# Layer 1: embedding projections inside the second layer norm, router and transposes by tiles of x, gate tiles on two pairs of banks

## What was changed

In layer 1 the eight projections of p are formed in the order 6, 7, 0, 1, 2, 3, 4, 5 and copied out of PSUM by ScalarE to a buffer of their own in SBUF: four inside the norm, one behind the transposes, three behind the first three gate tiles. Their weights come by two transfers of GpSimd's queue, as in layer 0, and not with the gate weights. The router's products go by tiles of x, with the transposes of the first three blocks of tokens between them. Gate tiles alternate between pairs 0 and 1. VectorE multiplies the sigmoid by the stored projection instead of by PSUM.

```diff
-        proj_out = ph[:, 0:KC * T].rearrange("p (k t) -> p k t", k=KC)
+        proj_out = [ph[:, at_:at_ + KC * T].rearrange("p (k t) -> p k t", k=KC) for at_ in (0, 7616)]
+        AUX = 12
...
-                    load(n + m, 1280 if l else 1024, io["w_ple_t"][l, m, :, 0:1280 if l else 1024])
+                    load(n + m, 1024, io["w_ple_t"][l, m, :, 0:1024])
...
-                if l == 0:
-                    pool.dma_start(ring[:, 0:6, 1088:1344], io["w_ple_t"][0, 0:6, :, 1024:1280].rearrange("m p c -> p m c")).then_inc(proj_w_in, 16)
+                pool.dma_start(ring[:, 0:6, 1088:1344], io["w_ple_t"][l, 0:6, :, 1024:1280].rearrange("m p c -> p m c")).then_inc(proj_w_in, 16)
...
-                if l == 0:
-                    pool.dma_start(proj_w67, io["w_ple_t"][0, 6:8, :, 1024:1280].rearrange("m p c -> p m c")).then_inc(proj_w_in, 16)
+                pool.dma_start(proj_w67, io["w_ple_t"][l, 6:8, :, 1024:1280].rearrange("m p c -> p m c")).then_inc(proj_w_in, 16)
...
                 def projection(i):
 
                     m = PROJ_ORDER[i]
-                    p = pair[3 - i % 2]
+                    p = pair[2 if l and i > 3 else 3 - i % 2]
                     if i == 0:
-                        pe.wait_ge(p_natural, 1)
-                        pe.wait_ge(proj_w_in, 32)
+                        pe.wait_ge(p_natural, l + 1)
+                        pe.wait_ge(proj_w_in, 32 * (l + 1))
                     if i < 2:
                         pe.wait_ge(emptied[3 - i], c.n[3 - i])
+                    elif l and i > 3:
+                        pe.wait_ge(aux_emptied, AUX + i)
+                        pe.wait_ge(xt_ready, 3)
                     else:
-                        pe.wait_ge(aux_emptied, i - 1)
+                        pe.wait_ge(aux_emptied, AUX * l + i - 1)
...
-                layer_norm(1 + 2 * l)
+                layer_norm(1 + 2 * l, projection)
+                projection(2)
+                projection(3)
                 if l == 1:
-                    pe.wait_ge(x_ready, KC * (2 + 2 * l))
-
                     all_empty()
-                    for tt in range(TT):
+                    pe.wait_ge(aux_emptied, AUX + 4)
+
+                    def natural(tt, kc):
                         rows = 128 if tt < 4 else NS
+                        return nc.tensor.transpose(pair[tt % 3][0:rows, 128 * kc:128 * kc + 128], x[:, kc, 128 * tt:128 * tt + rows], ident)
+
+                    for kc in range(KC):
+                        pe.wait_ge(x_ready, KC * (1 + 2 * l) + kc + 1)
+                        for tt in range(TT):
+                            rows = 128 if tt < 4 else NS
+                            last = mm(bank(6)[0:rows, NE * tt:NE * tt + NE], x[:, kc, 128 * tt:128 * tt + rows], wrt[:, kc, :],
+                                      start=(kc == 0 and tt == 0), stop=(kc == KC - 1), skip_group_check=True)
+                        if kc == KC - 1:
+                            last.then_inc(r_mm, 1)
+                        for tt in range(3):
+                            last = natural(tt, kc)
+                            if kc == KC - 1:
+                                last.then_inc(xt_mm, 1)
+                    for tt in (3, 4):
+                        pe.wait_ge(xt_ready, tt - 2)
                         for kc in range(KC):
-                            last = mm(bank(6)[0:rows, NE * tt:NE * tt + NE], x[:, kc, 128 * tt:128 * tt + rows], wrt[:, kc, :],
-                                      start=(kc == 0), stop=(kc == KC - 1))
-                    last.then_inc(r_mm, 1)
-                    for tt in range(TT):
-                        rows = 128 if tt < 4 else NS
-                        if tt >= 3:
-                            pe.wait_ge(xt_ready, tt - 2)
-                        for kc in range(KC):
-                            last = nc.tensor.transpose(pair[tt % 3][0:rows, 128 * kc:128 * kc + 128],
-                                                       x[:, kc, 128 * tt:128 * tt + rows], ident)
+                            last = natural(tt, kc)
                         last.then_inc(xt_mm, 1)
+                    projection(4)
                     pe.wait_ge(sel_ready, 1)
...
-                pe.wait_ge(p_natural, l + 1)
                 for m in range(8):
-                    job(n + m, (2 * m) % 4, 128, range(KC), xr, norm=1 + 2 * l if m == 0 else None)
-                    s = (2 * m + 1) % 4
-                    begin(s)
-                    product(s, lambda kc: ring[:, (n + m) % RING, 1024 + 128 * kc:1152 + 128 * kc], range(2),
-                            lambda kc: pt[:, kc, :], T // 2)
+                    job(n + m, m % 2, 128, range(KC), xr)
+                    if m < 3:
+                        projection(5 + m)
...
             def layer_norm(k):
...
-                if k == 1:
-                    projection(0)
+                if k in (1, 3):
+                    projection(0, k // 2)
...
-                if k == 1:
-                    projection(2)
-                    projection(3)
+                if k in (1, 3):
+                    projection(2, k // 2)
+                    projection(3, k // 2)
                 for kc in range(KC):
                     act.wait_ge(scaled, KC * k + kc + 1)
...
                 for m in range(8):
-                    s = (2 * m) % 4
-                    dve.wait_ge(emptied[s], c.take(s))
-                    got(s + 1)
-                    sv = halves(sg[:, m % 2, :])
-                    V.tensor_tensor(sv, sv, even(s + 1), ALU.mult).then_inc(emptied[s + 1], 1)
-                    dve.wait_ge(emptied[s + 1], c.n[s + 1])
+                    dve.wait_ge(emptied[m % 2], c.take(m % 2))
+                    dve.wait_ge(aux_emptied, AUX + PROJ_ORDER.index(m) + 1)
+                    link(V.tensor_tensor(sg[:, m % 2, :], sg[:, m % 2, :], proj_out[1][:, m, :], ALU.mult))
                     V.scalar_tensor_tensor(acc[:, m, :], x[:, m, :], ALPHA, sg[:, m % 2, :], ALU.mult, ALU.add).then_inc(ple_used, 1)
```

More of the change, by code:

```diff
@@ L485, in pt_slot @@
             return (b * (b + 1) // 2 + kt) % 2
+        PLE_USES = [[0] * 4, [4, 4, 0, 0]]
         FRONT_USES, AT = [], []
@@ L490, in build @@
             AT.append(at_)
-            FRONT_USES.append([n_[s] - uses_before(l, s) + 4 * l for s in range(4)])
+            FRONT_USES.append([n_[s] - uses_before(l, s) + PLE_USES[l][s] for s in range(4)])
         def halves(t):
@@ L1122, in _ @@
                 for s in range(4):
-                    c.n[s] = FRONT_USES[l][s] - 4 * l + uses_before(l, s)
+                    c.n[s] = FRONT_USES[l][s] - PLE_USES[l][s] + uses_before(l, s)
                 def projection(i):
                     m = PROJ_ORDER[i]
-                    p = pair[3 - i % 2]
+                    p = pair[2 if l and i > 3 else 3 - i % 2]
                     if i == 0:
-                        pe.wait_ge(p_natural, 1)
-                        pe.wait_ge(proj_w_in, 32)
+                        pe.wait_ge(p_natural, l + 1)
+                        pe.wait_ge(proj_w_in, 32 * (l + 1))
                     if i < 2:
                         pe.wait_ge(emptied[3 - i], c.n[3 - i])
+                    elif l and i > 3:
+                        pe.wait_ge(aux_emptied, AUX + i)
+                        pe.wait_ge(xt_ready, 3)
                     else:
-                        pe.wait_ge(aux_emptied, i - 1)
+                        pe.wait_ge(aux_emptied, AUX * l + i - 1)
                     w = ring[:, m, 1088:1344] if m < 6 else proj_w67[:, m - 6, :]
@@ L1421, in got, with projection @@
                 act.wait_ge(filled[s], c.take(s))
-            def projection(i):
-                act.wait_ge(aux_filled, i + 1)
-                A(halves(proj_out[:, PROJ_ORDER[i], :]), even(3 - i % 2), ACT.Copy).then_inc(aux_emptied, 1)
+            def projection(i, l):
+                act.wait_ge(aux_filled, AUX * l + i + 1)
+                A(halves(proj_out[l][:, PROJ_ORDER[i], :]), even(2 if l and i > 3 else 3 - i % 2), ACT.Copy).then_inc(aux_emptied, 1)
             def layer_norm(k):
@@ L1440, in layer_norm @@
                     A(cat[:, kc, :], src[:, kc, :], ACT.Square).then_inc(squares, 1)
-                if k == 1:
-                    projection(1)
+                if k in (1, 3):
+                    projection(1, k // 2)
                 if k == 0:
@@ L1600, in _ @@
                 for s in range(4):
-                    c.n[s] = FRONT_USES[l][s] - 4 * l + uses_before(l, s)
+                    c.n[s] = FRONT_USES[l][s] - PLE_USES[l][s] + uses_before(l, s)
                 layer_norm(1 + 2 * l)
                 if l == 0:
-                    projection(4)
+                    projection(4, 0)
                     act.wait_ge(stored, 16 * 6)
@@ L1615, in _ @@
                         if v == 0:
-                            projection(5)
+                            projection(5, 0)
                         if kind != "down":
@@ L1621, in _ @@
                             if v == 0:
```

(12 more changed lines are left out.)

## The computation

```python
x = layer_norm(ALPHA * x + mixed, ln1_g, ln1_b)
ple = jax.nn.sigmoid(x @ ple_w_gate) * (p @ ple_w_proj)
x = layer_norm(ALPHA * x + channel_mixer(x) + ple, ln2_g, ln2_b)
# channel_mixer of layer 1
logits = (x @ w_router).astype(F32) + b_router.astype(F32)
top_vals, top_idx = lax.top_k(logits, TOP_K_EXPERTS)
...
    y = y + gates[..., e:e + 1].astype(x.dtype) * swiglu(x, w_gate[e], w_up[e], w_down[e])
```

## Where the time went without the edit

| what | value |
|---|---|
| median of three runs | 2004.23 us |
| profiled execution's own time | 2005.78 us |
| its span | 2004.2 us |
| mean granted TensorE clock | 0.957 |
| TensorE matmul busy | 1850.5 us, 92% |
| VectorE busy | 899.5 us, 45% |
| ScalarE busy | 415.8 us, 21% |
| GpSimd busy | 232.3 us, 12% |

### One profiled run, no edit

One profiled execution on the slowest core, in us unless ns is written; L12 is line 12 of the kernel. 1 busy time (PEld: TensorE's weight loads), 2 busy tenths in 40 slices (PEclk: granted clock), 3 DMA queues, 4 the chain that ended last, 5 costly groups with the idle time before them and its releaser, 6 DMA issues.

```text
span 2004.2 us, 29665 instructions
## 1 busy us (share of the span) xinstructions
PE 1850.5 (92%) x10966; PEld 1552.7 (77%) x10966; DVE 899.5 (45%) x2265; ACT 415.8 (21%) x824; POOL 232.3 (12%) x415
## 2 busy tenths in 40 slices
PE   6999998899999999998898988899999999999973
PEld 4787664678888888876776655789999999999972
DVE  5895993455567564458739854410000000000005
ACT  5212434331100000104113443301000001001113
POOL 1233320102332000000420000020000000000110
PEclk7999998899999999998999999699999999999995
DMA  4536341315333222322354113044686687788751
GB/s 177 159 76 184 126 124 32 114 63 191 126 117 116 69 90 85 82 78 77 79 159 122 48 43 114 27 159 164 207 277 235 234 292 252 255 301 288 285 199 60
DMA packets 96960, 294.82 MB, mean 147 GB/s; under 512 B 22454, under 2 KB 25238, under 8 KB 96642
## 3 DMA queue, kind: packets, MB, share of 16 engines
q1 hardware_dynamic: 73394, 222.83, 32.2%
q0 software_dynamic: 23440, 70.22, 12.2%
HBM read 265.45 MB, written 37.77 MB: 151 GB/s over the span
## 4 chain that ended last, share of the span: by engine, by line
PE 74%; DVE 10%; ACT 6%; issue 2%; DMA 1%; POOL 0%; DVEq 0%; POOLq 0%; ACTq 0%; SPq 0%
PE pair L1369 26%; PE pair L1176 23%; PE pair L837 11%; PE pair L1066 2%; DVE phase L2029 2%; DVE cst L2028 1%; ACT cat L1440 1%; PE pair L1034 1%; ACT phase L1565 1%; ACT x_res L1456 1%; PE pair L1026 1%; DVE phase L2087 1%; PE pair L1259 1%; PE pair L1361 1%; PE pair L1322 1%
## 5 line engine op out<-in xcount | busy, mean ns | idle before, releaser
L1369 PE MATMUL pair<-phase,ring 128*128 128x136 f32 (+5 forms) x4224 | 539.9, 291 | 9.2 <-issue 7.9
L1369 PEld LDWEIGHTS pair<-phase,ring 128*128 128x128 f32 x4224 | 536.9, 191 | 11.4 <-issue 10.0
L837 PE MATMUL pair<-x_res,ring 128*128 128x272 f32 (+2 forms) x1152 | 286.9, 408 | 12.7 <-ACT x_res L1460 8.2
L837 PEld LDWEIGHTS pair<-x_res,ring 128*128 128x128 f32 x1152 | 223.9, 197 | 70.8 <-issue 18.0
L2542 DVE TENSOR_TENSOR phase<-sg,pair 128x136 f32<-128x136 f32 (+5 forms) x88 | 27.2, 309 | 363.3 <-ACT sg L1689 363.3
L1176 PE MATMUL pair<-phase,ring 128*128 128x272 f32 x560 | 139.2, 393 | 1.7 <-issue 1.7
L1176 PEld LDWEIGHTS pair<-phase,ring 128*128 128x128 f32 x560 | 106.0, 190 | 24.5 <-issue 2.9
L1176 PE MATMUL pair<-x_res,ring 128*128 128x272 f32 x416 | 104.9, 394 | 2.8 <-ACT x_res L1456 2.1
L1176 PEld LDWEIGHTS pair<-x_res,ring 128*128 128x128 f32 x416 | 78.5, 190 | 20.8 <-ACT x_res L1456 3.4
L1689 ACT ACTIVATE sg<-pair 128x136 f32<-128x136 f32 (+5 forms) x88 | 25.9, 295 | 328.3 <-PE pair L1369 328.3
L2545 DVE COPY phase<-pair 128x272 f32<-128x272 f32 (+5 forms) x32 | 15.0, 468 | 170.4 <-PE pair L1369 170.4
(11 more groups left out here) (457 smaller groups left out, 2467.3 us busy)
## 6 DMA issues: line engine op xcount, KB each, us to landing
ring<-w_gu_t SPq DMA_DIRECT2D x220, 512.0 KB, 3.9
ring<-w_dn_t SPq DMA_DIRECT2D x64, 704.0 KB, 5.2
ring<-w_in_t SPq DMA_DIRECT2D x28, 512.0 KB, 4.3
phase<-page_stage POOLq DMA_DIRECT2D x6, 2048.0 KB, 13.4
ring<-w_out_t SPq DMA_DIRECT2D x48, 256.0 KB, 2.6
ring<-w_dn_t SPq DMA_DIRECT2D x16, 512.0 KB, 3.5
ring<-w_ple_t SPq DMA_DIRECT2D x8, 640.0 KB, 6.1
gathered_x<-cst POOLq DMA_DIRECT2D x9, 512.0 KB, 10.3
```

The lines of the kernel that those rows point to most:

```text
L837: last = mm(pair[s][0:rows, 512 * half:512 * half + b - a], w(kc), rhs(kc)[:, a:b], start=(i == 0), stop=(i == len(kcs) - 1))
L1369: last = mm(pair[s][:, 512 * j:512 * j + CAPS[e]], w[:, 128 * kc:128 * kc + 128], src[:, kc, :], start=(kc == 0), stop=(kc == kn_ - 1))
```

## Measured

About level: a run takes 0.26% less time than it did.

The median is 1998.80 us over ten runs (1994.16 to 2000.81), against 2003.14 us for ten runs of the kernel before. The ratio is 0.9974, 95% interval 0.9964 to 0.9984: about 5 us faster (the two medians alone differ by 4.34 us), where 16 us were forecast.

What follows compares the result with a forecast made beforehand. The prediction took TensorE to bound the kernel where the change acts. It summed 9.2 us from projections leaving the gates plus 8 us ahead of them minus 0.9 us behind, about 16 us: 1988 us, between 1983 and 1994.

Steps and rivals of the forecast that it cites:

- the further 8 us forecast ahead of the gates: Before the gate tiles: the first gate tile starts near 1279 us instead of 1286.88, about 8 us earlier.
- The step that failed: Router and transposes by tiles of x: eight tiles of eight instructions, 155 to 185 ns each, 10 to 12 us.
- what follows the last tile: Before the first gate tile: two remaining transposes, projection 4 and the rank products take some 9 to 11 us.
- Projections leaving the gates: Gate stage: five of eight projections leave, about 1.84 us each, taking about 9.2 us from the path.
- The norm's projections delaying the last tile of x: Layer norm: projections ahead of the sums and their copies on ScalarE delay the last x by about 1.6 us.
- VectorE's last two steps: Behind the last gate: the sigmoid now stands ahead of these two steps, an estimated 0.9 us lost.
- Routing and scatter: Routing by VectorE and GpSimd: starts earlier too and should keep its slack; no size given.
- a way to a slower kernel: First three gate tiles at half clock after spread-out router products, 7.3 us longer each; about 2010 us; chance of slower 0.03.

## Afterwards

### Why the gain was a third of the forecast

**Main cause.** By the account of the traces, the kernel became about 5 us faster because five projections left the gate stage (the eight gate tiles with their projections), which fell by 8.48 us (75.27 to 66.79). It did not gain the further 8 us forecast ahead of the gates. There, in the front, from the end of the last output projection to the first gate tile, it lost 1.80 us (45.24 to 47.04), and 1.42 us more behind the gates. The reason in the front is that the router by tiles is not hidden under the writing of x: its thirteen instructions for each tile, where the forecast counted eight, take TensorE 2.54 us at half clock, while ScalarE delivers a tile in 0.74 us. Even at full clock, in the second tile, they take 1.44 us.

Before, TensorE idled 9.53 us and then worked 14.77 us on the router. After, router and transposes by tile take 17.7 us from the first tile of x, and the last router product ends 43.1 us after the start of the last output projections, against 44.4 us before: 1.26 us earlier. From there to the first gate tile it then takes 12.87 us instead of 9.81, 3.06 us more: projection 4 is new there, and the remaining transposes and the rank products run in part at half clock. The two make the 1.80 us by which the first gate tile starts later.

**The clock, shown.** The granted clock was 0.97 from 1258.4 to 1264 us and 0.50 from there to 1282 us, though TensorE was busy for 13.40 of the first 13.40 us. With the eight router columns repeated to 96 in the changed kernel, and the same number of instructions, the clock stayed at 1.00 through the router and the kernel took 1991.52 us, ratio 0.9947 against 0.9974: the front fell from 47.04 to 40.89 us. The idle gaps of the norm ahead do not explain the fall: a variant with eight columns and projection 4 moved into the gate stage had the same gaps (2.03 and 1.53 us) and the same norm as the one with 96, and its clock fell to 0.50 from the third tile on. So half clock is what TensorE had after narrow products. From the output projections to the experts the trace with 96 columns is 7.10 us shorter, and the medians differ by 7.28 us; that is a net figure, as its norm ended 1.69 us later and a tile with 96 columns takes 1.62 us. The Trainium skill, "TensorE: Matmul & The Clock Gate", Part 1, "The HAM clock gate", says that "the default state is throttled, and activity releases the throttle", and lists two states, 1.2 and 2.4 GHz. The traces agree with the two levels (0.50 and 1.00), but a TensorE that the profile shows as busy without a gap was not released by that: here it ran 13.40 us at 0.50, and in the kernel before through the router, 14.70 us.

**The step that failed.** The forecast sized the router and its transposes, from the first tile of x on, as "eight tiles of eight instructions each, at 155 to 185 ns", 10 to 12 us. The trace has thirteen instructions a tile: each of the five float32 router products is two (the router of before has 80 instructions for 40 products), and there are three transposes. The longer duration is already that of half clock (14.77 us for the 80 at 0.50 is 185 ns), the shorter that of the 40 transposes before, at 0.72. So it is the count that this term missed: thirteen instructions at the same durations make 16 to 19 us, and the measured time was 17.7 us. The count alone thus accounts for some 6 to 7 us of the 9.8 us by which the front missed (+1.8 measured, -8 forecast). At full clock the forecast time would have held for all thirteen: eight times the 1.44 us of the second tile is 11.5 us, an estimate. Part of the rest is what follows the last tile, 12.0 us measured against 9 to 11 forecast: it starts at half clock, with 3.68 us for 16 transposes and 3.21 us for projection 4, which took 1.97 and 2.07 us where the clock was full.

**The other terms of the forecast.**
- Projections leaving the gates: forecast 9.2 us, measured 8.48. The pace behind the first tile is as read before (9.17 us with a projection, 7.33 without); the first tile took 9.95 us instead of 9.27.
- The norm's projections delaying the last tile of x: forecast 1.6 us. It ended 29.53 us after the start of the last output projections before and 31.25 after, 1.72 us later. In the traces of the three variants that keep these projections in the norm it was 3.4 us, as there the clock fell inside the norm (0.74 to 0.75 instead of 1.00 in its last part).
- VectorE's last two steps ahead of the flag for which the transposes of the first expert wait: forecast 0.9 us lost, measured 1.42. The wait itself grew by 0.58 us (2.28 instead of 1.70 us from the last gate product to the transposes); the rest, 0.84 us, is the transposes and what follows them, with TensorE at 0.74 of full clock in that stretch, against 0.88 before.
- Routing and scatter stayed off the path: GpSimd asked for the first expert's rows at 1323.62 us, 35 us ahead of the transposes that need them. But they did not start earlier, as forecast, and lost slack: the scatter began 70.96 us after the start of the last output projections instead of 69.18, and the request was 44 us ahead before.

**The two halves are not independent.** The router by tiles alone made the kernel slower, 2007.21 us, ratio 1.0013 (1.0002 to 1.0024). The projections and gate tiles with the old router took 2001.78 us, ratio 0.9995 (0.9984 to 1.0006), which the interval does not tell from no change. In the traces of that stage the first is 2.98 us longer than before, the second 3.75 us shorter, and both together 5.26 us shorter. With the projections ahead of it the router has its first three tiles near full clock (1.19, 1.11 and 1.16 us for ten instructions, instead of 2.05, 1.92 and 1.92), and the rank products behind the transposes take 4.8 us instead of 7.1. Projection 4, which stands between transposes and rank products in the whole change, is not what shortens them: without it there they took 4.3 us. With the old order and projection 4 behind all 40 transposes, the clock is back before the gates: first gate tile 7.58 us at 1.00. The order alone does not explain that, as the kernel before has the same 40 transposes together and took 9.27 us; the runs leave open what does.

The forecast also named a way to a slower kernel, about 2010 us: half clock through the first three gate tiles, each 7.3 us longer. It did not come about: only the first tile was affected (clock 0.75), by some 2.4 us against a full-clock tile of 7.5.

### What to carry to other kernels

Work moved into an engine's idle time is free only if it keeps up with what feeds it: compare the time per tile of the moved work, with every instruction that the trace counts for it, to the time per tile of the producer. For small products on TensorE take that time at the clock of the stretch in which they will run; a busy row does not say that the clock is full. Where they must run, look at what comes behind them too, since it inherits the clock.

### What the runs showed of the hardware

With the router's columns repeated, ten router instructions took 1.31 us with 96 columns each, at a granted clock of 1.00; with 8 they took 1.92 us at 0.50. At full clock the two widths are close: 1.11 us with 8 columns in the second tile of the changed kernel.

The same norm, with the same instructions, had its projections 2 and 3 done in 3.83 us in the changed kernel and in 4.89 to 4.92 us in the three variants that keep them there (the old router, the 96 columns, projection 4 in the gate stage), which starts the router or its wait up to 1.7 us later. The granted clock in that part was 1.00 against 0.74 to 0.75. The programs do not differ ahead of it, and there is one trace of each, so what makes the clock fall there stays open, and a difference of that size between two single traces cannot be put down to a change.
